# Stick-breaking steps and latent-attention steps in turns, in a layer kernel on one core

**Profile.** One profiled execution on the slowest core, in us unless ns is written; L12 is line 12 of the kernel. 1 busy time (PEld: TensorE's weight loads), 2 busy tenths in 40 slices (PEclk: granted clock), 3 DMA queues, 4 the chain that ended last, 5 costly groups with the idle time before them and its releaser, 6 DMA issues.

```text
span 1840.6 us, 26432 instructions
## 1 busy us (share of the span) xinstructions
PE 1771.5 (96%) x10471; PEld 1621.2 (88%) x10471; DVE 1079.3 (59%) x1459; ACT 538.9 (29%) x977; POOL 493.7 (27%) x219
## 2 busy tenths in 40 slices
PE   7999999899999989999999999999999999999997
PEld 7998789565665758998899999999999999999987
DVE  7754457676555745553537765656556556566666
ACT  6120111475554523211413312112121120211234
POOL 1861122000000002432014433323333333333331
PEclk9999899999999999999979999999999999999998
DMA  5230110501111402423131111111111111111112
GB/s 212 82 110 24 49 36 35 159 12 46 58 46 46 144 24 86 135 89 145 73 123 46 35 46 46 34 46 46 34 46 46 34 46 46 39 41 46 46 32 104
DMA packets 34973, 119.28 MB, mean 65 GB/s; under 512 B 4944, under 2 KB 7984, under 8 KB 32464
## 3 DMA queue, kind: packets, MB, share of 16 engines
q1 hardware_dynamic: 32592, 108.76, 18.2%
q10 hardware_dynamic: 2304, 9.44, 1.5%
HBM read 100.73 MB, written 15.17 MB: 63 GB/s over the span
## 4 chain that ended last, share of the span: by engine, by line
PE 89%; DVE 6%; ACT 2%; issue 2%; DMA 0%; ACTq 0%; DVEq 0%; SPq 0%
PE scores L1849 33%; PE bank L1849 32%; PE scores L2081 3%; PE bank L2111 2%; PE bank L2134 2%; PE scores L1929 2%; PE bank L2152 2%; PE scores L2078 1%; DVE kbuf L1529 1%; PE bank L2128 1%; PE scores L1873 1%; PE bank L1860 1%; PE scores L2296 1%; PE scores L2094 1%; PE bank L2268 1%
## 5 line engine op out<-in xcount | busy, mean ns | idle before, releaser
L809 POOL TENSOR_TENSOR w_hi<-w_raw,zero 128x1024 fp32r<-128x1024 f32 x96 | 189.0, 1969 | 1270.6 <-PE bank L1849 569.7
L1849 PE MATMUL scores<-act_hi,w_hi 128*128 128x384 f32 x960 | 325.2, 339 | 0.0
L1849 PE MATMUL scores<-act_lo,w_hi 128*128 128x384 f32 x960 | 323.5, 337 | 0.0
L1849 PE MATMUL scores<-act_hi,w_lo 128*128 128x384 f32 x960 | 323.4, 337 | 0.0
L812 POOL TENSOR_TENSOR w_lo<-w_raw,w_hi 128x1024 fp32r<-128x1024 f32 x96 | 251.2, 2616 | 7.6
L1849 PEld LDWEIGHTS scores<-act_hi,w_hi 128*128 128x128 f32 x960 | 181.3, 189 | 0.6 <-issue 0.2
L1849 PEld LDWEIGHTS scores<-act_lo,w_hi 128*128 128x128 f32 x960 | 181.2, 189 | 0.3 <-issue 0.2
L1777 DVE TENSOR_TENSOR x<-bank,x 128x384 f32<-128x384 f32 x216 | 120.4, 558 | 103.6 <-PE bank L1849 103.6
L1849 PEld LDWEIGHTS scores<-act_hi,w_lo 128*128 128x128 f32 x960 | 181.2, 189 | 0.0
L1849 PE MATMUL bank<-act_hi,w_hi 128*128 128x384 f32 x528 | 177.7, 337 | 0.0
L1849 PE MATMUL bank<-act_hi,w_lo 128*128 128x384 f32 x528 | 177.4, 336 | 0.0
(11 more groups left out here) (341 smaller groups left out, 3312.3 us busy)
## 6 DMA issues: line engine op xcount, KB each, us to landing
w_raw<-wstream SPq DMA_DIRECT2D x108, 512.0 KB, 3.6
x_blk<-xT ACTq DMA_DIRECT2D x8, 576.0 KB, 4.7
x_mid<-x_blk ACTq DMA_DIRECT2D x8, 576.0 KB, 3.1
x<-x_mid SPq DMA_DIRECT2D x4, 1152.0 KB, 7.6
z<-cache_k SPq DMA_DIRECT2D x4, 1024.0 KB, 5.2
z<-cache_v SPq DMA_DIRECT2D x4, 1024.0 KB, 7.2
mk_c<-mk_c SPq DMA_DIRECT2D x4, 1024.0 KB, 13.0
mv_c<-mv_c SPq DMA_DIRECT2D x4, 1024.0 KB, 15.0
```

The costliest lines, as they stand in the source:

```text
L809: pool.tensor_tensor(w_hi[:, k], w_raw[:, k], zero[:].unsqueeze(2).to_broadcast([P, KB, P]), ALU.add).then_inc(w_rounded, 1)
L1849: mm = pe.matmul(out, w[:, k, at + kb], x(kb), start=first and kb == 0 and n == 0, stop=last and kb == n_kb - 1 and n == 2)
```

**Old kernel.**

- median of three runs: 1837.29 us (1828.96 to 1838.38)
- the profiled execution, its time / its span: 1842.39 us / 1840.6 us
- mean granted TensorE clock: 0.98
- PE busy: 1771.5 us (96%)
- DVE busy: 1079.3 us (59%)
- ACT busy: 538.9 us (29%)
- POOL busy: 493.7 us (27%)
- chain that ended last: PE 89%, DVE 6%, ACT 2%, issue 2%

**Task.**

```python
h = rmsnorm(x, p['g_mix'])
z = h @ p['w_in']
# latent attention (MLA), 8 heads: softmax(q k^T) v, on projections of a latent
q = (rmsnorm(cq, p['g_q_lora']) @ p['w_q_up'])
kv = (ckv_all @ p['w_kv_up'])
p = jax.nn.softmax(s, axis=-1)            # visible by chunks of 64 frames
# stick-breaking attention, 4 heads
z = jnp.einsum('bqhd,bkhd->bhqk', q, k) * SB_SCALE
log_beta = jax.nn.log_sigmoid(z)
log_keep = jnp.where(before, jax.nn.log_sigmoid(-z), 0.0)
between = lax.cumsum(log_keep, axis=3, reverse=True) - log_keep
a = jnp.where(before, jnp.exp(log_beta + between), 0.0)
o = jnp.einsum('bhqk,bkhd->bqhd', a, v)
# then
mixed = jnp.concatenate([o_mla, ret_y, o_sb], axis=-1)
x = x + mixed @ p['w_out']
x = x + memory_attend(...)
x = x + conv_ffn(...)
```

**Change tried.** The second stick-breaking pair and latent pair 0 take turns, step by step, with a stick-breaking step first. The four `sbs` steps move back in the list: from behind latent steps (0, 2), (1, 0), (1, 3), (2, 1) to behind (1, 0), (1, 3), (2, 1), (2, 4). The chunks of latent pair 0 go three to a turn from turn 2 on. The waits that spoke of "the last stick-breaking step" or "the step before" now look these up in the list.

```diff
-SB_S_AFTER = {(0, 2): 0, (1, 0): 1, (1, 3): 2, (2, 1): 3}
-STEPS = [("sb", p, tiles) for p in range(2) for tiles in (PACKS[4:] + PACKS[:4] if p == 0 else PACKS)]
-N_SB = len(STEPS)
+SB_S_AFTER = {(1, 0): 0, (1, 3): 1, (2, 1): 2, (2, 4): 3}
+STEPS = [("sb", 0, tiles) for tiles in PACKS[4:] + PACKS[:4]]
 FIRST, END, SB_S_STEP = [], [], []
 for _i in range(NP):
-    FIRST.append(len(STEPS))
+    FIRST.append(len(STEPS) + (_i == 0))
     for _k, _tiles in enumerate(PACKS):
+        if _i == 0:
+
+            STEPS.append(("sb", 1, _tiles))
         STEPS.append(("mla", _i, _tiles))
         if (_i, _k) in SB_S_AFTER:
...
+LAST_SB = max(_t for _t, _step in enumerate(STEPS) if _step[0] == "sb")
...
 for _n in range(NCK):
-    STEP_CHUNKS[2 + _n // 2][_n % 2 + 1].append((0, _n))
+    STEP_CHUNKS[2 + _n // 3][_n % 3].append((0, _n))
...
-            sp.wait_ge(s_ready, 2 * N_SB)
+            sp.wait_ge(s_ready, ITEM[LAST_SB][1] + 1)
...
-                if t >= 1:
-                    act.wait_ge(p_ready, ITEM[t - 1][hh] + 1)
+                before = [n for n in range(t) if STEPS[n][0] == "sb"]
+                if before:
+                    act.wait_ge(p_ready, ITEM[before[-1]][hh] + 1)
...
-                if t == N_SB + 1:
+                if t == LAST_SB + 2:
                     stick_breaking_queries()
...
-                if t == N_SB:
+                if t == LAST_SB + 1:
                     dve.memset(sb_rows[:], 0.0).then_inc(rows_zero, 1)
```

**Estimate beforehand.** The prediction took TensorE to bound the attention stage, so that at most its idle time could be won. Its terms, +1.5 + 4 - 3, gave about +2 us, 1839 us, range 1829 to 1849 us.

**Outcome.** New time over old: 1.0053, so slower.

| | before | after |
|---|---|---|
| median of nine runs | 1837.29 us (1827.76 to 1844.57) | 1848.14 us (1842.25 to 1850.75) |
| ratio, 95% interval | | 1.0053 (1.0031 to 1.0074) |
| the profiled execution, its time / its span | 1842.39 / 1840.6 us | 1848.04 / 1846.3 us |
| PE busy | 1771.5 us | 1774.0 us |
| DVE busy | 1079.3 us | 1075.0 us |

The change made the kernel 0.53% slower, about 10 us. The work is the same but for eight more table loads of 1.28 us on ScalarE, whose busy time grew by 9 us.

What follows compares the result with a forecast made beforehand.

Steps and rivals of the forecast that it cites:

- TensorE bounds the stretch: Attention stage, about 343 to 490 us: TensorE is busy for 10.64 of 11.25 us and 10.57 of 11.80 us.
- some 8 us of idle time can be won: Attention stage: TensorE's idle time over the whole stretch, some 8 us; realistic gain 1 to 4 us, in the alternating steps.
- at most the idle time can be won: Attention stage: no matmul is added or removed, so the gain cannot exceed TensorE's idle time, some 8 us.
- Three chunks to a turn in turns 2 to 5: Latent pair 0's eleven projection chunks: about 5 us added to steps 2 to 4, about 3.5 us off 6 and 7: +1.5 us.
- Eight table loads, and evacuations queued on VectorE: Alternating steps: 1.28 us loads before sigmoids, maxima and evacuations behind scans; +1 us for each of four pairs, +4 us.
- the 3 us that the sum took as the gain: Alternating steps of the second stick-breaking pair: TensorE idle time won, entered in the sum as -3 us.

**Why the direction was right and the size too small.**

**The main cause.** Both kernels put latent pair 1's projection chunks (pieces of TensorE work that fill its turns) three to a latent turn; in the changed one each latent turn stands behind a stick-breaking one. All chunks go through one bank, so each waits for the evacuation of the one before. VectorE comes to the first chunk's evacuation only behind the scans and products of the stick-breaking step (some 7 us for both heads) and the maxima of the latent one (some 3 us); in the third such turn the evacuation that is waited for is ScalarE's, behind exponentials that wait for these maxima. TensorE waits 2.4 us in each of three turns, where it waited 1.2 us or not at all in the old order, and comes back at half clock, which costs another 1.5 to 1.7 us (a chunk took 2.78 us for 1.49 us). With these eleven chunks dealt out about one to a turn, and nothing else changed, the kernel took 1838.24 us, ratio 0.9995 to before, where the changed kernel has 1.0053: as much as the whole loss. Over the stretch from the second step's scores to those of latent pair 1 that is 11.2 us. Whether it is fewer chunks to a turn or their later place in it was not told apart. Taking away only the first link, by letting VectorE evacuate the first chunk before the maxima, did not help in the whole time: one pair of turns fell from 24.4 to 20.9 us, but in the next the wait moved to a chunk that ScalarE evacuates, and the kernel took 1850.17 us, ratio 1.0059.

**The second cause, separate from it.** ScalarE changes its table at each turn, eight loads of 1.28 us more. One in two lies on the chain, ahead of the first sigmoid. With one table for both kinds of turn (Sigmoid in place of Exp, so other values) the stretch was 6.0 us shorter with the chunks bunched (ratio 1.0028) and 5.0 us shorter with them dealt out (ratio 0.9962); four loads of 1.28 us are 5.1 us. The Trainium skill's page "ScalarE: Activation LUTs", section "What ACT_TABLE_LOAD costs", has about 1283 ns for the load and about 1380 ns for a drain with it, 2.66 us per switch. This trace agrees with the load (1283 ns); the 5.0 us for four loads leave no room for the drain.

**Why these two add up to more than the loss.** Without both the stretch was 16.2 us shorter than in the changed kernel, while the changed kernel is 11.7 us above the old order with the sample steps at the same places (155.1 against 143.4 us). The difference is what the change won: the last stick-breaking turn took 10.87 us before and 5.95 us after, as TensorE no longer waits 1.55 us in it for VectorE's product and no longer runs at half clock behind that wait (granted clock 0.69 against 1.00).

Point by point:

- *TensorE bounds the stretch and some 8 us of idle time can be won, 1 to 4 us of it really.* The bound holds in the old steps shown, and with both costs taken away TensorE was busy for all of the three pairs of turns; in the changed kernel a chain through three engines set the pace, and TensorE was idle for 2.8 to 3.1 us of each pair. The gain was sized a little small: it was 4.9 us in one of these steps alone, the last stick-breaking one. That "at most the idle time can be won" does not hold: 3.4 us of the 4.9 us were busy time that the half clock had added. With both costs gone the stretch was 4.4 us shorter than in the old order with the sample steps at the same places (138.9 against 143.4 us).
- *Three chunks to a turn in turns 2 to 5: +5 us there, 3.5 us back, +1.5 us.* Right: alone, in the old order, +4.2 us, 2.3 us back, +1.9 us in the trace; the ratio of 1.001 (0.9989 to 1.0031) cannot be told from 1.
- *Eight table loads, and evacuations queued on VectorE: +1 us per pair of turns, +4 us in all.* This is the term that missed. Both mechanisms were named, and the price was far too low: three full pairs of turns took 24.4, 23.4 and 23.0 us where the same matmuls took about 20.5, 19.7 and 17.4 us in the old order, some 13 us more in these three alone. The load was treated as mostly hidden because ScalarE is busy for only 5 to 8 us of a turn; but it is on the chain once per pair, at its full 1.28 us. The queue was not added up: in the old order the evacuation stood behind one pair of maxima, now behind both heads' scans and products, a copy and both heads' maxima, in a row.
- *The clock was not in the sum at all.* The half clock behind the wait made 2.4 us cost 4.1 us in the first pair, and about as much in the two others. The Trainium skill's page "TensorE: Matmul & The Clock Gate", Part 1, section "What's actually happening", has the array's clock at 2.4 or 1.2 GHz by how busy it has recently been. The rows here agree: 0.54 granted in the 2.8 us behind the wait, 1.00 in the pairs of turns with the chunks dealt out, which have no such wait.
- *The sample steps' new places were left out.* They cost nothing: alone, ratio 0.9992 (0.997 to 1.0014).

The forecast of 1839 us, +2 us, stood on the right side of zero, and its range to 1849 us held the 1848.14 us, close to its upper end. That is in part luck: the cost was over three times the forecast one, and the last stick-breaking turn gave back 4.9 us by a clock that the sum did not have. With the 3 us that the sum took as the gain, the time would have been some 1850 us (an estimate, 1848.14 + 4.9 - 3), just outside the range. The ratio of 1.0053 is just over 0.5%, for which I had given 18%, and its interval (1.0031 to 1.0074) reaches into "within 0.5%", for which I had given 67%.

**What to carry to other kernels.**

When steps of two kinds are interleaved, write down for each queue what now stands ahead of the one small instruction that another engine waits for; busy shares don't show it. Filler work that goes through one buffer belongs one piece to a turn, at a place where its evacuation has a whole turn, not bunched in the turns of one kind. An alternation that changes ScalarE's table pays the load once per change on that side where the data are already there, and a short wait of TensorE can cost about two or three times its length by the clock behind it (here 2.4 us cost 4.1 us, and 1.55 us cost 4.9 us). Look also at the granted clock of a stretch before saying that only its idle time can be won.

**What the runs showed of the hardware.**

**GpSimd's splits stretch some of VectorE's instructions.** In the kernel before, four multiplies of probabilities by a row's scalar ran beside GpSimd's first split of the output weights (start, us; VectorE, then GpSimd):

```profile
640.90 3.67 DVE L1545 TENSOR_SCALAR prob<-prob,row_sum 128x640 f32<-128x640 f32 x2
```

```profile
639.91 1.89 POOL L809 TENSOR_TENSOR w_hi<-w_raw,zero 128x1024 fp32r<-128x1024 f32 x1 [331.47 <-DMA w_raw<-wstream]
641.88 2.47 POOL L812 TENSOR_TENSOR w_lo<-w_raw,w_hi 128x1024 fp32r<-128x1024 f32 x1
```

The other two multiplies, from 645.28 us, took 3.81 us beside the next two splits. In the old order with only the sample steps moved to their later places, GpSimd began at 651.11 us, and the same multiplies took 0.88 us for two:

```profile
641.55 0.88 DVE L1545 TENSOR_SCALAR prob<-prob,row_sum 128x640 f32<-128x640 f32 x2
```

From latent pair 3's first scores to the first of the sample streams' latent scores the kernel before took 46.7 us and the one with the moved steps 41.4 us. The copy from a bank (0.68 us) and the maxima (1.29 us for two) that ran beside the splits in the kernel before were not stretched. The Trainium skill's page "GPSIMD Engine Reference" has, in section "Specifications", row "SBUF interfaces", that these are shared with VectorE, with contention in a mode that uses both ports or with two inputs there; these rows agree as far as the multiplies go; which of the two conditions holds for them, no run shows. In the whole time this gain did not show beyond the interval.

**The clock's drop can outlast its cause, and not every wait brings one.** With VectorE's first evacuation moved ahead of the maxima, TensorE waited 2.97 us for ScalarE's instead, and the mean granted clock was 0.70 over the 25.3 us behind that turn, though TensorE was busy for 24.78 us of them; it was 0.50 up to 460.8 us, 17 us behind the wait. In the changed kernel it was 0.54 over the first 2.8 us behind a 2.4 us wait and 0.89 over the next 3.8 us. In the kernel before, a wait of 1.55 us was followed by 0.52 over 6.3 us, and waits of 1.23 us by no drop. With one table for both kinds of turn, a wait of 2.13 us in the first pair was followed by the lower clock (a chunk's four matmuls took 1.94 us, the values 3.21 us for 1.97 us) and one of 2.14 us in the second by none. What decides this was not tried.
